# First expert pass fed by one-hot products from SBUF, with routing of three token blocks during the last projection block

### Which function is being tuned?

```python
x = x + g1 * hybrid_mixer(...)                 # ends in merged @ w_o
h = rms_norm(x, norm2[l]) * (1.0 + sc2) + sh2
x = x + g2 * grouped_moe(h, ...)

def grouped_moe(h, w_router, router_bias, w1, w3, w2):
    scores = sigmoid(h @ w_router)
    biased = scores + router_bias
    grp_score = lax.top_k(biased.reshape(T, 4, 4), 2)[0].sum(-1)
    g_sel = argmax(grp_score, -1)              # one group of four experts for a token
    masked = where(expert_group == g_sel, biased, -inf)
    _, expert = lax.top_k(masked, 2)           # two experts in it
    ...                                        # tokens sorted by expert
    # per expert: (silu(xb @ w1[e]) * (xb @ w3[e])) @ w2[e]
```

### What was edited?

The logits, the choice of experts, the ranks and the places in the first pass of blocks 0 to 2 are computed during the last two steps of the output projection; those of block 3 follow behind it. The tokens of the first pass are no longer gathered: PE multiplies `xn` of each block, from SBUF, with a one-hot matrix, which gives the transposed tokens of the pass in two PSUM banks; ScalarE and VectorE scale four 128-column pieces each. The first slot table, the first gather and its transposes go. The sort of the experts stands on VectorE around the last four pieces, and the slot table for all passes stands within the first pass's second product. The next modulation is summed in four rows by four products, which go to device memory and come back as columns; the unread products go.

```diff
 # VectorE
+def choose(part, t0, t1):          # the routing steps of before, for blocks t0 to t1
+    v.wait_ge(sc_s, l * 2 + part + 1)
+    TT(biased[:, t0:t1, :], score[:, t0:t1, :], ...)
+    ...
+def first_tokens(part, t0, t1):
+    v.wait_ge(rk_r, l * 2 + part + 1)
+    ...
+    v.tensor_reduce(first_row[:, :, t0:t1], first_oh[:, :, t0:t1, :], X, ALU.add)
+    TT(first_tok[:, t0:t1], first_row[:, 0, t0:t1], first_row[:, 1, t0:t1], ALU.add)
+    for t in range(t0, t1):
+        ins = TS(first_hot[:, t, :], iota_b, 1.0, first_tok[:, t:t + 1], ALU.add, ALU.is_equal)
+    ins.then_inc(hs_s, 1)
 for k in range(8):
     ...
+    if k == 6:
+        first_tokens(0, 0, NT - 1)
     ...
+    if k == 5:
+        copy_partial(2)
+        v.wait_ge(lg_r, l * NT + 3)
+        finish_logits(1)
+        finish_logits(2).then_inc(lg_s, 1)
+        choose(0, 0, NT - 1)
+finish_logits(NT - 1).then_inc(lg_s, 1)
+choose(1, NT - 1, NT)
+first_tokens(1, NT - 1, NT)
 key = r_s[:, 64:80]
 STT(key, count, float(E), cst[:, C_KE:C_KE + E], ALU.mult, ALU.add)
-v.wait_ge(ft_r, l + 1)
-TS(table_1[:, 0:1], bank[2][:, 0:1], float(SEQ), float(SEQ - 1), ALU.add, ALU.min)
-TS(table_1[:, 1:2], bank[2][:, 1:2], float(NONE), None, ALU.add).then_inc(ft_s, 1)
 ...
 v.tensor_reduce(r_s[:, 80:80 + E], more, X, ALU.add)
+v.wait_ge(xo_r, l * 2 + 2)
+for c in range(4, NC):
+    ins = TS(xsT[:, 0, c, :], hot_bank(c)[:, c % 4 * P:(c % 4 + 1) * P], scale2(c), shift2(c), ALU.mult, ALU.add)
+ins.then_inc(xv_s, 1)
 # PE, in the steps of the output projection
+        if k == 6 and c == 1:
+            logits(1)
+            x_transposes(2)
+        if k == 6 and c == 4:
+            partial_logits(2)
+        if k == 6 and c == 6:
+            logits(2)
+        if k == 7 and c == 5:
+            ranks(0, NT - 1)
 # PE, behind them
+def first_tokens(c, t0, t1):
+    for t in range(t0, t1):
+        ins = pe.matmul(hot_bank(c)[:, c % 4 * P:(c % 4 + 1) * P], xn[:, t, :].rearrange("p (q c) -> p c q", c=NC)[:, c, :],
+                        first_hot[:, t, :], start=False, stop=t == NT - 1 and c % 4 == 3)
+    return ins
+pe.wait_ge(hs_s, l * 2 + 1)
+...
+for c in (0, 4):
+    pe.matmul(hot_bank(c)[:, :], ones_b, utri_b[:, 0:1].broadcast_to([P, 512]), start=True, stop=False)
+first_tokens(0, 0, NT - 1)
 x_transposes(NT - 1)
-logits(NT - 2)
+for c in range(1, 4):
+    first_tokens(c, 0, NT - 1)
 partial_logits(NT - 1)
+first_tokens(4, 0, NT - 1)
 logits(NT - 1)
-next_mod(0, 5)
-unread_products(2)
-...                                # ranks of all blocks
-slot_table(1, first_slot, places_b, fs_s, ft_r)
-next_mod(5, 2 * NC)
-unread_products(4)
+for c in range(5, NC):
+    first_tokens(c, 0, NT - 1)
+ranks(NT - 1, NT)
+pe.wait_ge(hs_s, l * 2 + 2)
+for c in range(NC):
+    ins = first_tokens(c, NT - 1, NT)
+    if c % 4 == 3:
+        ins.then_inc(xo_r, 1)
-pe.wait_ge(xg_s[0], l * (16 * gathers(0)) + 16)
-token_transposes(l * TR + TR_X0, 0, 0)
-slot_table(PASSES, slot_of, chosen, ds_s, tp_r)
 for p in range(PASSES):
     ...
+            if p == 0 and m == 0 and c < 4:
+                pe.wait_ge(xa_s, l * 4 + c + 1)
+            if p == 0 and m == 0 and c == 4:
+                pe.wait_ge(xv_s, l + 1)
+            if p == 0 and m == 1 and c == 0 and l < DEPTH - 1:
+                next_rows_sums()   # 4 products of 128x1 with 128x512
+            if p == 0 and m == 1 and c == 2:
+                slot_table(PASSES, slot_of, chosen, ds_s, tp_r)
             ins = up_tiles(p, m, 4 + m, c)
 # ScalarE
+        if t == NT - 2:
+            A(warm_x[:, 0:1], ones[:, 0:1], ACT.Sigmoid).then_inc(wx_s, 1)
+            scores(0, 0, NT - 1)
+            A(warm_x[:, 1:2], ones[:, 0:1], ACT.Sqrt).then_inc(wx_s, 1)
+scores(1, NT - 1, NT)
-tokens_out(l * TR + TR_X0, 0, 0)
+act.wait_ge(xo_r, l * 2 + 1)
+for c in range(4):
+    A(xsT[:, 0, c, :], hot_bank(c)[:, c * P:(c + 1) * P], ACT.Identity, scale=scale2(c), bias=shift2(c)).then_inc(xa_s, 1)
 # GpSimd
-wait(pool, ft_s, l + 1)
 wait(pool, x1, l * 8 + 8)
-gather(0)
 wait(pool, tb_s, l * 2 + 1)
 for p in range(1, 3):
     gather(p)
+if l < DEPTH - 1:
+    wait(pool, nr_s, l + 1)
+    pool.dma_start(mod_v[l + 1, 0], next_rows[0:P:32, :]).then_inc(nst_s, 16)
+    wait(pool, nst_s, l * 16 + 16)
+    pool.dma_start(mod_c[:, :, :], mod_d[l + 1, 0:2 * D].rearrange("(m c p) -> p m c", m=2, c=NC), ...).then_inc(nc_ld, 16)
 # SyncE
 wait(sp, xn_st, l * 64 + 64)
+wait(sp, xo_r, l * 2 + 2)
 load_w1(2, rank[2])
-wait(sp, xg_s[0], l * (16 * gathers(0)) + 16)
```

More of the change, by code:

```diff
@@ L48 @@
 ADA_IN = 2
-TR = 62
+TR = 60
 ROUNDS = 16
@@ L118, in gathers @@
 def gathers(b):
-    return (PASSES + 1 - b) // 2
+    return (PASSES - b) // 2
 def scatters(b):
@@ L244, in trunk @@
         warm_e = sb("warm_e", [P, 1])
+        warm_x = sb("warm_x", [P, 2])
         rstd = sb("rstd", [P, NT])
@@ L331, in trunk @@
         mod_acc = (reg_d[:, 0:2048], reg_a[:, 2048:4096])
-        wo_t = reg_f[:, 0:1024].rearrange("p (b n) -> p b n", b=2)
+        wo_t = reg_b[:, 4352:5376].rearrange("p (b n) -> p b n", b=2)
+        vb_flat = vb[:, :, :].rearrange("p t n -> p (t n)")
+        next_rows = vb_flat[:, 0:512]
+        first_hot = vb_flat[:, 512:1024].rearrange("p (t n) -> p t n", t=NT)
         sq_j = reg_f[:, 1024:2048]
@@ L417, in logit_bank, with hot_bank @@
         def logit_bank(t):
-            return bank[2 if t < NT - 1 else 3]
+            return bank[2]
         def wo_bank(k):
-            return bank[4 + k % 4]
+            return bank[4 + (k + 2) % 4]
+        def hot_bank(c):
+            return bank[6 + c // 4]
         c_in_s = sem("consts_loaded")
@@ L440, in trunk @@
         nb_s = sem("next_bias_loaded")
+        nr_s = sem("next_mod_rows_ready")
+        nst_s = sem("next_mod_rows_stored")
+        nc_ld = sem("next_mod_columns_loaded")
         nl_s = sem("next_piece_loaded")
@@ L504, in trunk @@
         tb_s = sem("slot_table_ready")
-        fs_s = sem("first_pass_slots_of_tokens")
-        ft_r = sem("first_pass_table_psum_ready")
-        ft_s = sem("first_pass_table_ready")
+        wx_s = sem("sigmoid_and_root_tables_loaded_ahead")
+        hs_s = sem("first_pass_one_hots")
+        xo_r = sem("first_pass_tokens_psum_ready")
+        xa_s = sem("first_pass_tokens_copied_by_act")
+        xv_s = sem("first_pass_tokens_copied_by_vector")
         ord_s = sem("expert_order_ready")
@@ L912, in gather @@
                     b = p % 2
[L913 to L916, removed]
+                    if p >= 3:
+                        wait(pool, tr_r, l * TR + (TR_X0 + 3 * (p - 2) - 1))
+                    pool.indirect_dma_start(xg[:, b, :], None, xn_d, bass.IndirectOffsetOnAxis(table[:, p:p + 1], 0),
                                             bounds_check=SEQ - 1, oob_is_err=False).then_inc(xg_s[b], 16)
@@ L922, in scatter @@
                     wait(pool, y_e, (l * PASSES + p) * 2 + 2)
-                    at = table_1[:, 1:2] if p == 0 else table[:, PASSES + p:PASSES + p + 1]
+                    at = table[:, PASSES + p:PASSES + p + 1]
                     pool.indirect_dma_start(ys_d, bass.IndirectOffsetOnAxis(at, 0), ysb[:, b, :], None,
                                             bounds_check=2 * SEQ - 1, oob_is_err=False).then_inc(ys_st[b], 16)
-                wait(pool, ft_s, l + 1)
                 wait(pool, x1, l * 8 + 8)
-                gather(0)
+                if l < DEPTH - 1:
+                    pool.dma_start(next_rows[0:P:32, :], b_ada_v[l + 1, 0]).then_inc(nb_s, 16)
                 wait(pool, tb_s, l * 2 + 1)
@@ L932, in _ @@
                     gather(p)
+                if l < DEPTH - 1:
+                    wait(pool, nr_s, l + 1)
+                    pool.dma_start(mod_v[l + 1, 0], next_rows[0:P:32, :]).then_inc(nst_s, 16)
+                    wait(pool, nst_s, l * 16 + 16)
+                    pool.dma_start(mod_c[:, :, :], mod_d[l + 1, 0:2 * D].rearrange("(m c p) -> p m c", m=2, c=NC),
+                                   allow_slow_non_contiguous=True).then_inc(nc_ld, 16)
                 wait(pool, tb_s, l * 2 + 2)
@@ L1164, in x_columns, with scores @@
                       ACT.Copy).then_inc(tr_e, 1)
+                def scores(part, t0, t1):
+                    act.wait_ge(lg_s, l * 2 + part + 1)
+                    A(reg_f[:, t0 * E:t1 * E], logit[:, t0:t1, :].rearrange("p t e -> p (t e)"), ACT.Sigmoid).then_inc(sc_s, 1)
                 for t in range(NT):
@@ L1169, in _ @@
                         act.wait_ge(x1, l * 8 + 2 * t + 1)
-                        A(sq_j[:, 0:512], x[:, t, 0:512], ACT.Square, accum_out=ssq_h[:, 0:1]).then_inc(sqh_s, 1)
-                        for k in range(2):
-                            x_columns(t - 1, k)
+                        A(xn[:, t, 0:512], x[:, t, 0:512], ACT.Square, accum_out=ssq_h[:, 0:1]).then_inc(sqh_s, 1)
                         act.wait_ge(x1, l * 8 + 2 * t + 2)
-                        A(sq_j[:, 512:D], x[:, t, 512:D], ACT.Square, accum_out=ssq[:, t:t + 1]).then_inc(sq_s, 1)
```

(164 more changed lines are left out.)

22 lines of the change are left out of this document (9 added, 13 removed).

### What does the profiler show before the change?

How to read it: one execution, slowest core, us unless ns; L and a number is a source line. 1 busy time by engine, 2 the same in 40 slices (tenths; PEclk the granted TensorE clock), 3 DMA queues, 4 the chain that set the end, 5 groups by cost and what they waited for, 6 DMA issues and landing times.

```text
span 1493.0 us, 19643 instructions
## 1 busy us (share of the span) xinstructions
PE 1426.9 (96%) x7668; PEld 794.1 (53%) x7669; DVE 666.5 (45%) x1368; ACT 397.5 (27%) x934; POOL 73.5 (5%) x104
## 2 busy tenths in 40 slices
PE   4998999999998999999999999999999989999997
PEld 2665666777744443343346675677775433343333
DVE  6587676475733411111166887553332260111115
ACT  3227555100112211221142485440000122112112
POOL 1000000000000101100010000000000000011000
PEclk9999999999999899999999999999999999999999
DMA  9963036224274799999977603310306279999994
GB/s 323 371 219 111 2 113 227 85 72 149 63 309 155 282 407 388 425 419 423 375 290 281 174 1 114 114 43 1 113 0 239 94 274 370 409 403 421 425 412 194
DMA packets 113359, 346.77 MB, mean 232 GB/s; under 512 B 26582, under 2 KB 57414, under 8 KB 99888
## 3 DMA queue, kind: packets, MB, share of 16 engines
q1 hardware_dynamic: 87616, 305.68, 53.4%
q0 software_dynamic: 9008, 31.41, 5.7%
q10 hardware_dynamic: 16640, 8.39, 1.9%
HBM read 331.55 MB, written 21.00 MB: 236 GB/s over the span
## 4 chain that ended last, share of the span: by engine, by line
PE 87%; DMA 6%; DVE 4%; ACT 1%; issue 1%; DVEq 1%; SPq 0%; POOLq 0%; ACTq 0%
PE bank L2396 18%; PE bank L2086 13%; PE bank L2407 9%; PE bank L2293 7%; PE bank L2133 7%; PE bank L2016 6%; PE bank L2172 4%; DMA ring<-in_w 3%; PE bank L2228 2%; PE bank L2192 2%; PE bank L2242 2%; PE bank L2201 2%; PE bank L1976 2%; PE bank L1947 2%; DMA ring<-in_w_ada 2%; PE bank L2069 1%
## 5 line engine op out<-in xcount | busy, mean ns | idle before, releaser
L2396 PE MATMUL bank<-ring,reg_b 128*32 128x512 f32 (+2 forms) x1312 | 267.0, 599 | 1.4 <-ACT reg_b L1197 1.4
L2396 PEld LDWEIGHTS bank<-ring,reg_b 128*32 128x32 f32 (+2 forms) x1312 | 86.3, 125 | 136.9 <-issue 135.0
L2407 PE MATMUL bank<-ring,reg_b 128*32 128x512 f32 (+2 forms) x768 | 141.5, 594 | 5.3 <-DMA ring<-in_w 4.0
L2016 PE MATMUL bank<-ring,hT 128*128 128x256 f32 (+3 forms) x448 | 128.6, 448 | 1.0 <-ACT reg_b L1044 1.0
L2293 PE MATMUL bank<-ring,reg_b 128*128 128x512 f32 x256 | 113.0, 596 | 0.0
L2133 PE MATMUL bank<-reg_a,ring 128*128 128x512 f32 x256 | 112.7, 593 | 0.0
L2016 PEld LDWEIGHTS bank<-ring,hT 128*128 128x128 f32 x448 | 84.8, 190 | 42.9 <-issue 16.3
L1197 ACT ACTIVATE reg_b<-bank,cur 128x128 f32<-128x128 f32 x176 | 64.0, 470 | 161.2 <-PE bank L2362 161.2
L1811 DVE TENSOR_TENSOR reg_d<-bank,reg_c 128x512 f32<-128x512 f32 x44 | 30.3, 691 | 134.6 <-PE bank L2407 134.4
L2407 PEld LDWEIGHTS bank<-ring,reg_b 128*32 128x32 f32 (+2 forms) x768 | 47.6, 123 | 77.2 <-issue 74.7
L2086 PE MATMUL bank<-hT,ring 128*128 128x256 f32 x384 | 88.1, 379 | 0.0
(11 more groups left out here) (354 smaller groups left out, 1965.5 us busy)
## 6 DMA issues: line engine op xcount, KB each, us to landing
ring<-in_w SPq DMA_DIRECT2D x72, 2048.0 KB, 15.3
ring<-in_w_ada SPq DMA_DIRECT2D x16, 2048.0 KB, 11.6
reg_a<-in_w SPq DMA_DIRECT2D x12, 2048.0 KB, 12.9
hT<-in_w SPq DMA_DIRECT2D x12, 2048.0 KB, 15.3
ring<-in_w_in SPq DMA_DIRECT2D x9, 2048.0 KB, 7.8
ring<-in_w_ada SPq DMA_DIRECT2D x16, 512.0 KB, 9.5
vb<-in_w_ada ACTq DMA_DIRECT2D x16, 512.0 KB, 3.9
ring<-in_w_o SPq DMA_DIRECT2D x4, 2048.0 KB, 9.2
```

The source lines that it names most:

```text
L2016: ins = pe.matmul(bank[z_bank(k)][:, 0:n], hT[:, c, t * P:(t + 1) * P], w[:, c, :], start=c == 0, stop=c == NC - 1)
L2396: ins = pe.matmul(bank[bk][at:at + n, :], xsT[:, p % 2, c, at:at + n], slot(MOE_SLOT[j, m], NC, F)[:, c, :], start=c == 0, stop=c == NC - 1)
L2407: ins = pe.matmul(bank[6 + h][at:at + n, :], uT[:, c, at:at + n], slot(MOE_SLOT[j, 2], 4, D)[:, c, h * 512:(h + 1) * 512], start=c == 0, s ...
```

### What were the times without the change?

| what | value |
|---|---|
| time, median of three runs | 1498.03 us |
| profiled execution: span | 1493.0 us |
| PE / DVE / ACT / POOL busy share | 96% / 45% / 27% / 5% |
| layer 0, 474.3 to 495.4 us: PE busy, mean clock, DMA share | 14.16 of 21.10 us, 0.68, 0.54 |
| layer 0, 495.4 to 697.0 us: the same | 199.67 of 201.60 us, 0.99, 0.98 |
| layer 1, 1199.9 to 1221.2 us: the same | 14.62 of 21.30 us, 0.84, 0.55 |
| layer 1, 1221.2 to 1422.0 us: the same | 198.87 of 200.80 us, 1.00, 0.99 |

### What was predicted before the run?

The prediction took pass 1's gather and its list to limit the gain from an earlier pass 0. Minus 1 us and plus 2 for the lower clock made about 1 us slower, 1499 us, range 1492 to 1504.

### Faster or slower?

The kernel now needs 1.4% more time.

The kernel with the change takes 1518.87 us (median, 1512.82 to 1521.97) against 1497.6 us for the kernel before in the same runs: ratio 1.0139, interval 1.0117 to 1.0162. It is 21 us slower.

The account below looks back on a forecast made before the run.

Parts of the forecast that it names:

- the gather for pass 1 becomes the end of the chain: Expert stage: pass 1's gather lands near 510, about 1 us ahead of PE's 511.16; only 5 us of earlier pass 0 usable.
- pass 0 starts 5 to 7 us sooner: First expert pass: one-hot products replace slot table, gather and transposes; only block 3's remain at the end; 5 to 7 us.
- the list comes 2 to 3 us later: Pass 1's list: sort waits for last products and four evictions, slot table stands behind pass 0's up-projections; 2 to 3 us.
- 1 to 1.5 us in the projection: Ahead of the last projection block's end PE takes block 2's router products, logits, ranks and a wait: 1 to 1.5 us.
- the gather lands 9.7 us after its issue: Pass 1's gather in layer 0: issued near 500.3, landing near 510, with the 9.7 us seen before.
- a lower clock costs 1 us a layer: PE idles some 5 us ahead of pass 1 and the filler products go: 1 us a layer for lower clock.
- layer 1, with a shorter chain, gains nothing and layer 0 a little: Pass 1's gather: about 1 us ahead of PE's request in layer 0; nothing gained in layer 1, where the chain was shorter.
- The way to a faster kernel, 1491 us: Strongest other side: PE fills waits, list not late, 5 us slack counts in either layer, less 1.5 us; faster had chance 0.31.

### Why was the prediction wrong?

The main cause: with the change the list for the second pass's gather is ready 11 us later in the layer, and the gather then takes 12.5 in place of 9.7 us. Less the 5 us by which it had been early, the second pass's transposes start 8.8 us later (105.7 against 96.9 us from the first product of the projection); PE waits 8.4 us for them (7.3 in layer 1), and its clock falls. When the gathers for the second and third pass took a fixed list that is ready early (so other tokens than they should), and nothing else was moved, 16.2 of the 21 us came back. Two things make the list late: the stride of the one-hot products, which cost 11.6 us, and the order of the work around the sort, worth 8.2 us, each measured by taking it away alone.

- That the gather for pass 1 becomes the end of the chain, and a faster pass 0 counts for little: right. It is the mechanism that the runs showed, though the gather landed 9 us behind the time at which PE had asked for it before, and not 1 us ahead.
- That pass 0 starts 5 to 7 us sooner: wrong in the kernel as changed, which starts it 81.1 us from the first projection product, as before. The one-hot products read every eighth column of `xn` as the stationary operand, and each of those weight loads took 335 ns, against 190 ns of the output projection's, which are also 128 by 128 in f32; their instructions, two to a product, came every 0.24 us. With adjacent columns (which hand the first pass its features in another order) the loads took 192 ns, pass 0 started 5.6 us sooner, and the kernel took 1507.31 us, 11.6 us less. The estimate held for cheap loads only. The Trainium skill, "Advanced Engine Details and Errata", section "SBUF Cachelines", speaks of lines of 16 bytes and of a penalty where every access falls in another line. Every eighth f32 is a step of 32 bytes, and the trace agrees: 335 against 192 ns.
- That the list comes 2 to 3 us later, on top of 1 to 1.5 us in the projection: this is the failed step. The projection's part measured 1.5 us, as said. The rest measured 9.4 us: 3.0 for one-hot products ahead of the last logits, 4.6 for the wait and the scaling inside the sort, 1.8 for the slot table's place. I had named the last two and priced them too low together, and had counted the one-hot products of blocks 0 to 2 as hidden behind VectorE's choosing, where they stand on PE ahead of the logits that the sort needs. The runs bear this division out. With adjacent columns the 3.0 us went: those products then cost the logits 1.4 us in place of 4.4, and the shorter routing behind them makes up for it. With the wait and the scaling taken off VectorE and the slot table earlier, the products untouched, the 4.6 us went, and the kernel took 1510.69 us, 8.2 us less. The slot table's 1.8 us went whole only with both together.
- That the gather lands 9.7 us after its issue: wrong, 12.5 us in layer 0 and 11.5 in layer 1 (before, this gather took 9.8 and 8.9). In layer 0 before, two loads of 2 MB were issued 4 to 4.5 us ahead of it; now three are, 4 to 6 us ahead, after a stretch from 491 to 503 us in which the DMA engines were idle, because these loads wait for the same sort. With the fixed list, issued with no load of weights in flight, it landed in 4.2 us, as the first pass's gather had in the kernel before (4.3 us). With adjacent columns and the earlier sort and slot table together it still landed in 11.8 us, with a third load issued 0.14 us after the gather. So six traces place the longer landing with the loads beside it; no run changed that alone. The Trainium skill, "DMA: Bandwidth & Descriptors", section "Issuing engines are not separate DMA queues", says that transfers run on the same 16 DMA engines and interleave whichever engine issued them; these landings agree, in that the gather takes longer the more loads lie beside it.
- That a lower clock costs 1 us a layer: near. The clock was at 0.52 to 0.50 from 515 to 527 us, behind PE's idle stretch, and the second pass's first products took 15.76 us where 13.95 us stood before: 1.8 us (1.2 in layer 1, with 15.15 us).
- That layer 1, with a shorter chain, gains nothing and layer 0 a little: both lost 11.1 us. From the last block's end to the first pass layer 1's chain was not shorter before, 21.3 us against 21.1. What was shorter was the first pass's up products, 13.87 us against 15.73, so that PE asked sooner and the gather was 3.9 us early there against 4.8 in layer 0.
- The way to a faster kernel, 1491 us, asked that the list not be late. With adjacent columns and the earlier sort and slot table together the gather was issued within 1.2 us (layer 0) and 1.9 us (layer 1) of before, about what the longer projection costs, and the kernel still took 1500.18 us, with 4.3 and 5.6 us of waiting for the gather.

What stays open: the 2.9 us by which the kernel with adjacent columns and the earlier sort and slot table is still slower than the kernel before (ratio 1.0023). Its profile puts them with the landing and the lower clock, but that was not tried by itself: the second pass starts 1.1 us sooner than before in layer 0 and 2.0 us later in layer 1, and its first products take 15.33 and 15.49 us in place of 13.95, which is 1.4 and 1.5 us.

### What carries over to other kernels?

When a transfer is taken off a chain, follow the next consumer's transfer too: what counts is when its list is ready and what else is in flight then, not when the first consumer starts. New work on an engine has to be priced where it stands in that engine's order, ahead of what others wait for, and with the operand's stride as well as its shape. Where a sort releases both large loads and a small gather, as here, both start together after it, and the small one can land late: 12.5 us after its issue in place of 4.2 with no load beside it.

### What did the runs show of the hardware?

A weight load of 128 by 128 f32 took 192 ns from adjacent columns and 335 ns with a step of 32 bytes (medians of 128 loads each), so that at full clock the instructions, two to a product of 128 by 128 by 128, came every 0.11 and 0.24 us. The Trainium skill, "TensorE: Matmul & The Clock Gate", section "LDWEIGHTS (loading the stationary operand)", lets the time go by the number of columns; with the same 128 columns the measurement gives two times, so here the step counts as well. A gather of 128 rows of 4 KB landed in 4.1 to 4.3 us with no load of weights in flight, in 8.9 and 9.8 us behind two loads of 2 MB, and in 11.4 to 12.5 us (eight gathers) where a third load was issued ahead of it or within 0.2 us behind it.
